# Conditioning summed in columns on TensorE, GLU weights loaded in halves, and GLU gates of two tiles ahead of their values

**Trace summary.** The page is one execution under the profiler, slowest core; times in us unless marked ns, Lnnn a source line. Parts: engine busy times, 40 slices in busy tenths (PEclk is TensorE's granted clock), DMA queues, the critical chain, the costliest instruction groups (busy, mean ns, idle before and its releaser), DMA issues.

```text
span 1417.8 us, 21262 instructions; the slowest of 8 cores (1385.1 to 1417.8 us)
## 1 busy us (share of the span) xinstructions
PE 1351.2 (95%) x6630; PEld 646.2 (46%) x6630; DVE 753.0 (53%) x1284; ACT 593.8 (42%) x925; POOL 354.9 (25%) x318
## 2 busy tenths in 40 slices
PE   5989979999799998899999999999999999999997
PEld 1445535545465543344444444444444444444443
DVE  5174444423455577247448538538627726835734
ACT  0254424427576755125324424523514613623533
POOL 0412200005565533013113204203203203302301
PEclk9999989999999999899999999999999999999999
DMA  9989978645755588858457456447537636645733
GB/s 293 322 278 173 171 158 169 119 137 125 146 126 138 115 276 164 188 197 255 146 208 250 156 192 234 150 182 236 204 134 239 221 149 210 236 178 179 267 123 145
DMA packets 109693, 269.00 MB, mean 190 GB/s; under 512 B 6032, under 2 KB 74000, under 8 KB 92176
## 3 DMA queue, kind: packets, MB, share of 16 engines
q1 hardware_dynamic: 67600, 234.09, 48.8%
q0 software_dynamic: 16640, 16.78, 11.4%
q10 hardware_dynamic: 25344, 16.78, 3.8%
HBM read 245.60 MB, written 50.33 MB: 209 GB/s over the span
## 4 chain that ended last, share of the span: by engine, by line
PE 78%; DMA 11%; SPq 4%; DVE 3%; issue 2%; ACT 1%; POOL 0%; DVEq 0%; ACTq 0%; POOLq 0%
PE ps L331 46%; PE ps L339 7%; PE ps L499 7%; PE ps L364 7%; PE ps L451 6%; DMA sb_R<-scr_a 4%; DMA sb_gt_f<-w_ada 3%; PE ps L461 2%; DMA sb_xn<-x 2%; SPq L1297 2%; PE ps L323 1%; DMA sb_wb<-w_in 1%; SPq L1186 1%; SPq L1299 1%; PE ps L353 1%
## 5 line engine op out<-in xcount | busy, mean ns | idle before, releaser
L331 PE MATMUL ps<-sb_hT,sb_wb 128*128 128x512 bf16 x2560 | 579.7, 381 | 10.1 <-DMA sb_wb<-w_in 4.7
L331 PEld LDWEIGHTS ps<-sb_hT,sb_wb 128*128 128x128 bf16 x2560 | 250.6, 98 | 314.9 <-issue 16.0
L331 PE MATMUL ps<-sb_hT,sb_glu_all 128*128 128x512 bf16 x896 | 199.7, 381 | 0.5 <-ACT sb_hT L515 0.5
L1154 POOL TENSOR_TENSOR sb_S<-sb_S,sb_sq 128x512 f32<-128x512 f32 x56 | 75.7, 1351 | 446.1 <-ACT sb_sq L621 442.4
L1056 POOL TENSOR_TENSOR sb_small<-sb_small 128x1 f32<-128x1 f32 x92 | 63.0, 685 | 291.1 <-DVE sb_small L732 196.3
L331 PEld LDWEIGHTS ps<-sb_hT,sb_glu_all 128*128 128x128 bf16 x896 | 88.0, 98 | 102.3 <-issue 3.6
L1167 POOL TENSOR_TENSOR sb_t32a<-sb_ys,sb_meanB 128x512 f32<-128x512 bf16 x64 | 83.8, 1321 | 178.4 <-DVE sb_meanB L962 100.1
L1005 DVE TENSOR_TENSOR sb_mbt<-ps,sb_sg 128x512 bf16<-128x512 f32 x64 | 44.3, 692 | 149.7 <-PE ps L339 149.7
L451 PE MATMUL ps<-sb_wb,sb_hT 128*128 128x512 bf16 x512 | 123.2, 384 | 0.0
L499 PE MATMUL ps<-sb_s,sb_wb 128*128 128x512 bf16 x512 | 122.3, 382 | 0.0
L339 PE MATMUL ps<-sb_ys,sb_wb 128*128 128x512 bf16 x512 | 121.6, 380 | 0.0
(11 more groups left out here) (113 smaller groups left out, 1428.6 us busy)
## 6 DMA issues: line engine op xcount, KB each, us to landing
sb_wb<-scr_w SPq DMA_DIRECT2D x125, 1024.0 KB, 7.0
sb_xn<-x SPq DMA_DIRECT2D x32, 512.0 KB, 18.0
sb_xf<-x SPq DMA_DIRECT2D x32, 512.0 KB, 8.9
out<-sb_xf SPq DMA_DIRECT2D x30, 512.0 KB, 3.7
sb_ada<-w_ada SPq DMA_DIRECT2D x8, 1024.0 KB, 20.8
scr_a<-sb_aTs ACTq DMA_DIRECT2D x16, 512.0 KB, 14.8
sb_R<-scr_a SPq DMA_DIRECT2D x16, 512.0 KB, 5.2
scr_y<-sb_yR ACTq DMA_DIRECT2D x32, 256.0 KB, 4.8
```

The lines of the kernel that those rows point to most:

```text
L331: last = pe.matmul(b[:, :], w[:, kc, (n % 4) * 128:(n % 4) * 128 + 128], h_strip(i, kc), start=(kc == 0), stop=(kc == 7))
L1154: pool.tensor_tensor(out=S2[:, :], in0=S2[:, :], in1=sq[j % 2][:, :], op=ALU.add).then_inc(sem["pool_s2"], 1)
```

**Timings so far.**

- time, median (lowest, highest of 2): 1416.53 us (1415.78, 1417.28)
- the profiled execution: its own time, span of its slowest core: 1419.15 us, 1417.8 us
- spans of the 8 cores: 1385.1 to 1417.8 us
- granted TensorE clock of the cores, mean: 0.983 to 0.990
- busy share PE, PEld, DVE, ACT, POOL: 95%, 46%, 53%, 42%, 25%
- chain that ended last: PE, DMA, SP queue, DVE: 78%, 11%, 4%, 3%
- TensorE busy, stretch 0 to 10 us, 10 to 20, 20 to 30: 0.00, 7.14, 6.13 us
- DMA rate in 10 to 40 us: 335 to 354 GB/s, share 0.99 to 1.00
- TensorE busy in 45 to 48 us, 48 to 51 us, with granted clock: 1.81 us at 0.50, 3.00 us at 0.50
- TensorE busy in 180 to 220 us: 30.01 of 40.00 us
- one in-projection job of TensorE (8 matmuls) in the chain of waits: 1.73 us
- loads of the residual gate (512 KB), issue to landing, median: 18.5 us

**Computes.**

```python
for l in range(DEPTH):                      # DEPTH = 1
    mod = c @ w_ada[l] + b_ada[l]           # (B, 1024) @ (1024, 3072)
    shift, scale, gate = jnp.split(mod, 3, axis=-1)
    h = rmsnorm(x, g_pre[l]) * (1.0 + scale[:, None, :]) + shift[:, None, :]
    p = h @ w_in[l]                         # eight blocks of 1024 columns
    # A: a = val * sigmoid(glu); causal depthwise conv of 31; layernorm; silu; * silu(z); @ w_conv_out
    # B: gelu(u) * (tril(w_s) layernorm(gelu(v)) + b_s) * silu(z); @ w_sgu_out
    merged = sigmoid(gA) * y_a + sigmoid(gB) * y_b
    x = x + gate[:, None, :] * (merged @ w_o[l])
return rmsnorm(x, g_final)
```

**Patch.** The conditioning: TensorE multiplies each block of `w_ada` as 16 stationary f32 tiles of 128x128 by a column of `c` (moving, two columns wide), and sums over the blocks into one bank, so shift and scale come out as columns; the rows, the copy by ScalarE and the sums on VectorE are gone. The GLU weights are loaded and cast in 32 pieces of 256 KB instead of 16 of 512 KB: first half of the gates, x of tile 1, second half of the gates, values. The order on TensorE becomes gates of tile 0 (in halves), transposes of tile 1, gates of tile 1, values of tile 0, first four values of tile 1, then as before from the transposes of tile 2 on. VectorE takes the statistics of x of tile 1 right after `h` of tile 0, those of tile 2 between the last values of tile 0, and the first two `gate_acc` behind all values of tile 0; `h` of tile 1 is shared between ScalarE and VectorE. The sigmoids of tile 1 get eight buffers of their own, where the Toeplitz tiles come later.

```diff
-    o = [("row", 0, 0), ("row", 0, 1)] + [("tr", 0, k) for k in range(6)]
-    o += [("mod", 0, 0), ("tr", 0, 6), ("tr", 0, 7)]
-    for i in range(NT):
+    o = [("mod", 0, 0)] + [("tr", 0, k) for k in range(8)]
+    o += [("gate", 0, j) for j in range(8)] + [("tr", 1, k) for k in range(8)]
+    o += [("gate", 1, j) for j in range(8)] + [("val", 0, j) for j in range(8)] + [("val", 1, j) for j in range(4)]
+    for i in range(1, NT):
         if i == 2:
             o += [("mod", 0, 1), ("mod", 0, 2)]
         if i == 4:
             o += [("mod", 0, 3), ("mod", 0, 4)]
-        if i == 0:
-            o += [("gate", 0, j) for j in range(8)] + [("val", 0, j) for j in range(8)]
-            o += [("tr", 1, k) for k in range(8)]
-            continue
-        o += [("gate", i, j) for j in range(4)] + [("val", i, j) for j in range(4)]
-        o += [("gate", i, j) for j in range(4, 8)]
+        if i > 1:
+            o += [("gate", i, j) for j in range(4)] + [("val", i, j) for j in range(4)]
+            o += [("gate", i, j) for j in range(4, 8)]
...
 def h_ready(i, kc):
-    if i == 0:
-        return ("act_hT" if kc % 2 == 0 else "dve_hT", kc // 2 + 1)
-    return ("act_hT", 4 + 8 * (i - 1) + kc + 1)
+    if i < 2:
+        return ("act_hT" if kc % 2 == 0 else "dve_hT", 4 * i + kc // 2 + 1)
+    return ("act_hT", 8 * (i - 1) + kc + 1)
...
-        gate_f = [at("gate_f%d" % k, (112 + 4 * k) * KB, [128, 2, T], F32) for k in range(8)]
-        val_f = [at("val_f%d" % k, (144 + 4 * k + (8 if k > 3 else 0)) * KB, [128, 2, T], F32) for k in range(8)]
+        glu_f = [at("glu_f%d" % k, (128 + 2 * k) * KB, [128, T], F32) for k in range(16)]
...
-        sg0 = sg + [at("sgx%d" % k, Z + 38.5 * KB + KB * k, [128, T], BF16) for k in range(4)]
+        sg01 = [sg + [at("sgx%d" % k, Z + 38.5 * KB + KB * k, [128, T], BF16) for k in range(4)],
+                [at("sgy%d" % k, Z + 8 * KB + KB * k, [128, T], BF16) for k in range(8)]]
...
+        maskT = at("maskT", Z + 16 * KB, [128, 128], F32)
...
-            rows = [take("row", 0, half) for half in range(2)]
+            mod = take("mod", 0, 0)
+            on.wait_ge("dve_init", 4)
+            pe.matmul(mod[:, 0:32], ones32[:, :], zero32[:, :], start=True, stop=False)
             on.wait_ge("ld_const", 32)
 
-            def shift_row(kc):
+            def modulation(kc):
+
                 on.wait_ge("ld_ada%d" % kc, 16)
-                for half in range(2):
-                    last = pe.matmul(rows[half][0:1, :], col(C_C, kc), ada_st[kc][:, half * 512:(half + 1) * 512],
-                                     start=(kc == 0), stop=(kc == 7))
-                    if kc == 7:
-                        last.then_inc(sem["pe_row"], 1)
+                for q in range(16):
+                    last = pe.matmul(mod[:, 2 * q:2 * q + 2], ada_st[kc][:, q * 128:(q + 1) * 128],
+                                     cols[:, C_C * 8 + kc:C_C * 8 + kc + 2], start=False,
+                                     stop=(kc == 7 and q == 15))
+                if kc == 7:
+                    last.then_inc(sem["pe_mod"], 1)
 
             for kc in range(6):
-                shift_row(kc)
-            for kc in range(6):
+                modulation(kc)
+            for kc in range(7):
                 transposes(0, kc)
-            shift_row(6)
-            shift_row(7)
-            b = take("mod", 0, 0)
-            on.wait_ge("dve_init", 1)
-            on.wait_ge("dve_ada", 16)
-            for q in range(8):
-                pe.matmul(b[:, 16 + 2 * q:18 + 2 * q], acc[:, q * 128:(q + 1) * 128],
-                          ones32[:, 0:2], start=True, stop=True)
-            on.wait_ge("act_row", 2)
-            for q in range(8):
-                last = pe.matmul(b[:, 2 * q:2 * q + 2], srow[0:1, q * 128:(q + 1) * 128], ones32[0:1, 0:2],
-                                 start=True, stop=True)
-            last.then_inc(sem["pe_mod"], 1)
-            transposes(0, 6)
+            modulation(6)
+            modulation(7)
             transposes(0, 7)
 
-            def first_tile(kind, cast0):
-
-                jobs = [None] * 8
-                for kc in range(8):
-                    on.wait_ge("pool_cast", cast0 + kc + 1)
+            def gate_rows(jobs, half, kcs):
+
+                for kc in kcs:
+                    on.wait_ge("pool_cast", 8 * half + kc + 1)
                     on.wait_ge(*h_ready(0, kc))
-                    for j in range(8):
+                    for j in range(4 * half, 4 * half + 4):
                         if kc == 0:
-                            jobs[j] = take(kind, 0, j)
-                        w = gluw[(0 if kind == "gate" else 1) + 2 * (j // 4)]
-                        last = pe.matmul(jobs[j][:, :], w[:, kc, (j % 4) * 128:(j % 4) * 128 + 128], h_strip(0, kc),
-                                         start=(kc == 0), stop=(kc == 7))
+                            jobs[j] = take("gate", 0, j)
+                        last = pe.matmul(jobs[j][:, :], gluw[2 * half][:, kc, (j % 4) * 128:(j % 4) * 128 + 128],
+                                         h_strip(0, kc), start=(kc == 0), stop=(kc == 7))
                         if kc == 7:
-                            last.then_inc(sem["pe_" + kind], 1)
-
-            first_tile("gate", 0)
-            first_tile("val", 8)
-            for kc in range(8):
+                            last.then_inc(sem["pe_gate"], 1)
+
+            jobs = {}
+            gate_rows(jobs, 0, range(8))
+            gate_rows(jobs, 1, range(6))
+            for kc in range(4):
                 transposes(1, kc)
+            gate_rows(jobs, 1, (6, 7))
+            for kc in range(4, 8):
+                transposes(1, kc)
+            for j in range(8):
+                in_proj("gate", 1, j, gluw[0 if j < 4 else 2])
+            for j in range(8):
+                on.wait_ge("pool_cast", 24 if j < 4 else 32)
+                in_proj("val", 0, j, gluw[1 if j < 4 else 3])
+            for j in range(4):
+                in_proj("val", 1, j, gluw[1])
...
             for kc in (0, 2, 4, 6):
                 h_out(0, kc)
-            for i in range(NT):
+            for j in range(4):
+                glu_gate(0, j)
+            for u in range(4):
+                x_scale(1, u)
+            for j in range(4, 8):
+                glu_gate(0, j)
+            for kc in (0, 2, 4, 6):
+                h_out(1, kc)
+            for j in range(8):
+                glu_gate(1, j)
+            for u in range(4):
+                x_scale(2, u)
+            store_a(0, 0)
+            store_a(0, 1)
+            store_a(1, 0)
+            for kc in range(8):
+                h_out(2, kc)
...
-            def ada(kc):
-                on.wait_ge("ld_ada%d" % kc, 16)
-                for blk in range(2):
-                    sl = slice(blk * 512, blk * 512 + 512)
-                    src = ada_st[kc][:, 1024 + blk * 512:1536 + blk * 512]
-                    if kc == 0:
-                        dve.tensor_scalar(out=acc[:, sl], in0=src, scalar1=col(C_C, 0), scalar2=None,
-                                          op0=ALU.mult).then_inc(sem["dve_ada"], 1)
-                    else:
-                        on.wait_ge("dve_ada", 2 * kc + blk - 1)
-                        dve.scalar_tensor_tensor(out=acc[:, sl], in0=src, scalar=col(C_C, kc),
-                                                 in1=acc[:, sl], op0=ALU.mult,
-                                                 op1=ALU.add).then_inc(sem["dve_ada"], 1)
...
-                ada(u)
                 xprep_b(0, u)
-            for kc in range(4, 8):
-                ada(kc)
...
+            dve.tensor_tensor(out=mod_cols, in0=bank("mod", 0, 0)[:, 0:32:2],
+                              in1=cols[:, C_BSH * 8:C_BSH * 8 + 16], op=ALU.add).then_inc(sem["dve_stat"], 1)
...
+            def h_odd(i):
+                for kc in (1, 3, 5, 7):
+                    on.wait_ge("pe_tr", 8 * i + kc + 1)
+                    dve.tensor_scalar(out=h_strip_by_phase(i, kc), in0=phases(bank("tr", i, kc)[:, :]),
+                                      scalar1=a_col[:, kc:kc + 1], scalar2=shift_col[:, kc:kc + 1], op0=ALU.mult,
+                                      op1=ALU.add).then_inc(sem["dve_hT"], 1)
+
+            h_odd(0)
+            for u in range(4):
+                xprep_a(1, u)
+            h_odd(1)
+            for j in range(8):
+                glu_val(0, j)
+                if j >= 4:
+                    xprep_a(2, j - 4)
+            gate_acc(0)
+            gate_acc(1)
+            for i in range(1, NT):
...
+                if nxt and i > 1:
+                    for u in range(2):
                         xprep_a(i + 1, u)
                 for j in range(4):
                     glu_val(i, j)
-                    if nxt and i > 0 and j < 2:
+                    if nxt and i > 1 and j < 2:
...
+                    on.wait_ge("dve_aT", 16)
...
             def cast_rows(n):
-                kc = n % 8
```

(142 more changed lines are left out.)

6 lines of the change are left out of this document (removed).

**Effect.** Change in run time: +1.9%.

The changed kernel is slower: the ratio to the kernel before is 1.0188, with a 95% interval of 1.0107 to 1.0270, which is 27 us of 1417 (1416.96 x 0.0188). In a second set of runs, on another chip, the same kernel came to 1.0270 (1.0239 to 1.0301; medians 1436.56 us and 1402.34 us).

What follows compares the result with a forecast made beforehand. Only the first 110 us are reordered; behind them TensorE (95% busy) was taken as the bound. Terms of -1.5 and +2 us summed to about 0, giving 1416 us, 8 times in 10 between 1408 and 1424 us.

Steps and rivals of the forecast that it cites:

- the price of a conditioning pass: Conditioning on TensorE: sixteen calls for a block take 3.84 us, so the columns come near 47.4 us, 3.5 us later.
- a lower clock: Whole kernel: needed as well for a time over 1445 us; slower by over 2% was given 0.03.
- The opening: Start of the kernel up to the transposes of tile 2: gives back 1 to 2 us in all.
- x of tile 1 landing earlier: Ahead of the second gate half: removes TensorE's 4.2 us wait and about 1 us around it at the lower clock.
- The wait in tile 1: Gate sums behind all values of tile 0 issue the next loads late, near 107 us: 1 to 4 us of waiting.
- The strongest way to slower: Late loads of the gate sums stop tile 1 for 12 us and the later ones too: 1428 us, still within 2%.
- The 10.0 us wait in tile 3: Hangs on loads issued behind a transpose of the same pass and moves along with it.

**Why the prediction was wrong.**

The main cause of the slower kernel is the new conditioning: 192 of its 256 small passes on TensorE stood alone and ran at the pace of the lower of the two clocks, 214 ns each, where the prediction had 120 ns. Added alone to the kernel before, it made that 1.75% slower (1.00 to 2.49%), about 24 us; with the whole change but the old conditioning the kernel was 0.78% slower (0.41 to 1.15%), about 11 us. The whole change measured 1.88% and, again, 2.70%.

- The prediction forecast 1416 us (1408 to 1424), with 0.95 for a change within 2%. The ratio of 1.0188 puts the kernel at about 1444 us, outside the range. Whether it is more than 2% slower the first set leaves open (1.07 to 2.70%); in the second it is (2.39 to 3.01%).
- The step that failed is the price of a conditioning pass. It was taken from eight small f32 matmuls of the kernel before, 1.92 us for 16 passes, 120 ns each, and carried to 256 passes: 3.84 us for a block of w_ada, and columns at 47.4 us, 3.5 us late. Measured were 41.09 us for the first 192 passes (214 ns each, 6.85 us for a block) and 10.55 us for the last 64, and the columns stood at 68.8 us, 24.9 us later than before (43.9 us). The first six blocks make 18 us of the 21.4 us by which the columns missed the forecast (41.09 - 23.0), the last two 2.9 us (10.55 - 7.7). The direction of the term was right, its size off by a factor of seven.
- Why the price did not carry over: the 16 passes it came from followed transposes and matmuls of 512 columns and ran at a granted clock of 1.00. In the changed kernel the passes stand alone for 41 us. Right behind the transposes they came every 110 ns at a granted clock of 1.00 and a DMA share of 0.92, and every 214 ns once the clock had fallen to 0.50, also with the DMA idle. Before that, at the same slow pace of 213 ns, the record reads 1.00; that the array was at 1.2 GHz there is read from the pace, not from the record. With 20 matmuls of constants ahead and one behind every four passes, the first four passes took 0.44 us at 1.00, and four alike 0.71 us two us later at 0.50, with a DMA share of 0.89 and 0.90; so it is the clock, and neither the form of the pass nor the load. That the opening runs slowly could be seen in the kernel before: there four f32 passes of 512 columns took 3.57 us at 11 us and 1.88 us at 25 us. The prediction named a lower clock only as what it would take to pass 1445 us.
- The opening was forecast 1 to 2 us earlier; the transposes of tile 2 started 19.8 us later (128.5 us against 108.7 us, mean of the cores). With the old conditioning the rest of the change brought them forward by 3.1 us (105.6 us). So the gain that the prediction saw in x of tile 1 landing earlier (4.2 us of waiting and about 1 us at the lower clock) was real, but smaller.
- The wait in tile 1 was named with its mechanism (gate sums behind all values of tile 0, hence late loads of the next two blocks), but put at 1 to 4 us; it measured 8.6 us on the mean core (6.8 to 11.6 us). From the transposes of tile 2 to the end of tile 1 the changed kernel took 21.2 us (149.7 - 128.5) against 10.4 us (119.1 - 108.7). With the first two sums moved ahead it took 10.5 us (139.1 - 128.6), which shows the cause.
- The strongest way to slower named the late loads, at 1428 us, and missed that the conditioning could be dearer than the calls it was priced by. The 10.0 us wait in tile 3 did move along as forecast: the largest wait of the kernel before was 9.3 us on the mean core, the one in tile 3 of the changed kernel 7.2 us, and the wait in tile 1 came on top.

What stays open: the 0.8% that remains with the old conditioning. When the first two gate sums move ahead too, the mean core needs 8.7 us less from the transposes of tile 2 to the end of tile 1 (12.8 us instead of 21.5 us), but those transposes start 3.7 us later, and the ratio stays at 1.0079. The remainder is not a matter of one slow core: over several executions on the same chip the mean core took 1401.3 us against 1392.0 us, 9.3 us more. Where it arises was not found; no run put back the halves of the weights or the order of the GLU jobs by themselves, and no trace of the kernel before was taken on these chips. The same holds for the changed kernel with the sums moved (1.0260).

**What to carry over.**

Take the price of many small TensorE calls from a stretch in which the engine does what it will do in the new kernel: a row measured right behind full matmuls is a price at the upper clock, and calls with two moving columns alone ran at about twice that. Compare it with the rate at which the data lands at both prices; here the forecast of 3.84 us was near the 3.1 us in which a block lands, and the measured 6.85 us was more than double. And when an engine's sums free a buffer for the next load, moving them behind other work moves the load as well, into whatever traffic then runs.

**What the hardware showed that was not expected.**

- The granted clock of the record was 1.00 from 11 to 52 us while the small passes came every 213 ns, the pace of the stretch recorded at 0.50 (214 ns) and not of those behind the transposes at 1.00 (110 ns). Identical passes of 512 columns took 3.57 us for four and then 1.88 us for four under the same recorded 1.00, and 3.57 us again under a recorded 0.50.
- TensorE busy 100% of the time did not keep the upper clock: it fell from 1.00 to 0.50 at 61 to 62 us in the middle of unbroken small passes, and with a 512-column matmul of constants every 1.09 us it still stayed at 0.50.
- At the lower clock the pace of the small passes was the same beside a DMA share of 1.01 (213 ns) and with the DMA idle (214 ns).
